# Own tokens' row scales by matmul, three weight slots moved, and a second warm-up batch, in a joined two-block kernel on 8 cores

**Trace summary.** How to read it: one execution, slowest core, us unless ns; L and a number is a source line. 1 busy time by engine, 2 the same in 40 slices (tenths; PEclk the granted TensorE clock), 3 DMA queues, 4 the chain that set the end, 5 groups by cost and what they waited for, 6 DMA issues and landing times.

```text
span 834.2 us, 12017 instructions; the slowest of 8 cores (830.1 to 834.2 us)
## 1 busy us (share of the span) xinstructions
PE 806.3 (97%) x4669; PEld 589.2 (71%) x4669; DVE 475.5 (57%) x1008; ACT 340.7 (41%) x671; POOL 41.0 (5%) x112
## 2 busy tenths in 40 slices
PE   7999999999999999999999999999999999979986
PEld 6887777777777788888864658999999396323321
DVE  4979999999888675687876882422200143011001
ACT  5476988888787743423223444100011010000100
POOL 2000000301030030000010000000000000000000
PEclk8999999999999999999999999999999999998887
DMA  8341454445534223323999425999999999999994
GB/s 243 98 130 51 104 124 102 126 102 118 109 104 100 88 89 101 101 72 101 326 337 332 149 76 167 332 348 282 293 301 323 290 324 344 321 343 321 331 332 167
DMA packets 49336, 168.95 MB, mean 203 GB/s; under 512 B 5632, under 2 KB 6912, under 8 KB 49280
## 3 DMA queue, kind: packets, MB, share of 16 engines
q1 hardware_dynamic: 46032, 158.81, 59.2%
q0 software_dynamic: 2240, 7.34, 5.4%
q10 hardware_dynamic: 1008, 2.03, 0.8%
HBM read 167.83 MB, written 0.33 MB: 202 GB/s over the span
## 4 chain that ended last, share of the span: by engine, by line
PE 82%; DVE 7%; DMA 6%; ACT 3%; issue 2%; SPq 0%; DVEq 0%
PE pb L1021 14%; PE pb L854 12%; PE pb L855 11%; PE pb L856 11%; PE pb L1029 10%; PE pb L1211 5%; DMA wb<-in_ffn_out 5%; PE pb L965 4%; PE pb L1158 2%; PE pb L1228 2%; PE pb L1100 2%; PE pb L1080 2%; PE pb L1110 1%; DVE CV L1820 1%; DMA H<-in_x 1%
## 5 line engine op out<-in xcount | busy, mean ns | idle before, releaser
L854 PE MATMUL pb<-XR,wr 128*128 128x512 f32 x344 | 141.6, 412 | 0.0
L855 PE MATMUL pb<-XL,wr 128*128 128x512 f32 x344 | 135.1, 393 | 0.0
L856 PE MATMUL pb<-XR,wl 128*128 128x512 f32 x344 | 135.0, 392 | 0.0
L1648 DVE TENSOR_TENSOR wl<-raw,wr 128x1024 fp32r<-128x1024 f32 (+1 forms) x60 | 72.1, 1202 | 25.2 <-ACT wr L1345 25.1
L1345 ACT ACTIVATE wr<-raw 128x1024 fp32r<-128x1024 f32 (+1 forms) x60 | 62.3, 1038 | 58.2 <-PE pb L856 55.6
L854 PEld LDWEIGHTS pb<-XR,wr 128*128 128x128 f32 x344 | 65.1, 189 | 16.5 <-issue 3.6
L1021 PE MATMUL pb<-XW,wb 128*128 128x130 f32 (+1 forms) x640 | 74.1, 275 | 2.4 <-DVE SG L2036 1.6
L856 PEld LDWEIGHTS pb<-XR,wl 128*128 128x128 f32 x344 | 65.0, 189 | 14.4
L1021 PEld LDWEIGHTS pb<-XW,wb 128*128 128x128 f32 x640 | 72.7, 190 | 3.1 <-DVE SG L2036 2.0
L855 PEld LDWEIGHTS pb<-XL,wr 128*128 128x128 f32 x344 | 65.3, 190 | 12.7 <-issue 0.2
L1820 DVE SCALAR_TENSOR_TENSOR CV<-U,vec,CV 128x512 f32<-128x512 f32 x72 | 54.1, 752 | 2.6
(11 more groups left out here) (420 smaller groups left out, 1260.9 us busy)
## 6 DMA issues: line engine op xcount, KB each, us to landing
raw<-in_ssm_in SPq DMA_DIRECT2D x40, 512.0 KB, 3.8
wb<-in_mix_rows SPq DMA_DIRECT2D x26, 512.0 KB, 5.5
wb<-in_ffn_in SPq DMA_DIRECT2D x24, 512.0 KB, 12.4
wb<-in_ffn_out SPq DMA_DIRECT2D x17, 512.0 KB, 15.4
wb<-in_ffn_a SPq DMA_DIRECT2D x17, 512.0 KB, 18.5
DB<-cum POOLq DMA_DIRECT2D x28, 256.0 KB, 5.0
wb<-in_mla_in SPq DMA_DIRECT2D x11, 512.0 KB, 11.0
raw<-in_ssm_out_a SPq DMA_DIRECT2D x8, 512.0 KB, 3.7
```

The costliest lines, as they stand in the source:

```text
L854: e.matmul(o, r, xr, start=first, stop=False)
L855: e.matmul(o, r, xl, start=False, stop=False)
L856: return e.matmul(o, l, xr, start=False, stop=last)
L1648: e.tensor_tensor(wl[j % NS][:, 0:width(j)], raw[j % NR][:, 0:width(j)], wr[j % NS][:, 0:width(j)].bitcast(F32), ALU.subtract).then_inc(s_ ...
```

**Old kernel.**

| what | value |
|---|---|
| median of 3 runs | 835.95 us (835.88 to 836.11) |
| profiled execution | 835.94 us, span 834.2 us on core 5 |
| spans of the 8 cores | 830.1 to 834.2 us |
| PE busy | 806.3 us, 97% |
| DVE busy | 475.5 us, 57% |
| ACT busy | 340.7 us, 41% |
| DMA | 168.95 MB, mean 203 GB/s |

**Task.**

```python
def first_block(x, positions, ...):
    cos, sin = rope_tables(positions)
    h = x
    h = h + mamba2_mixer(rms_norm(h, g_pre[0]), ...)
    k_nope, k_rope, v = mla_shared_kv(h, ...)      # rms_norm(h), down projection, norm, up
    h = h + mla_mixer(rms_norm(h, g_pre[1]), k_nope, k_rope, v, cos, sin, ...)
    return rms_norm(h, g_final)

def mla_mixer(h, k_nope, k_rope, v, cos, sin, w_in, g_q, w_uq, w_out):
    cq, gate = jnp.split(h @ w_in, [Q_LORA], axis=-1)
    q = (rms_norm(cq, g_q) @ w_uq)...
    o = causal_block_attention(...)
    return (o * jax.nn.silu(gate)) @ w_out

def second_block(x, ...):
    x = x + 0.5 * swiglu(rmsnorm(x, ffn1_norm), ffn1_w_in, ffn1_w_out)
    x = x + hybrid_mixer(rmsnorm(x, mix_norm), w_in, ...)
    x = x + 0.5 * swiglu(rmsnorm(x, ffn2_norm), ffn2_w_in, ffn2_w_out)
    return rmsnorm(x, final_norm)
```

**Patch.** Three things at once. A host-made table `window` (128 x 4 x 130, zeros and ones) is loaded into the second half of SG, and four matmuls of the broadcast column of roots with it give RSW directly; the `choose` of RSW is gone, and the root is computed after half of the `choose` of TBW. The gated attention output is written over SG instead of a tile of its own in H, so H[2048:3072] becomes a slot at AT_LATENT, with the unused end of after_xl; H[3072:] becomes one at AT_ATTENDED and SG one at AT_OUT, where it was one at AT_V. The total number of slots stays. And 16 matmuls of fp32r zeros (260 and 130 columns) follow the 13 warm-up matmuls.

```diff
@@ -44,13 +44,12 @@
 
 
 ONCE = [("mla_out", 0), ("mla_out", 1)]
-NB_EARLY, NB_SPLIT, NB_LATENT, NB_SCORED, NB_ATTENDED, NB_OUT, NB_V, NB_ROWS = 12, 10, 7, 4, 3, 2, 1, 1
+NB_EARLY, NB_SPLIT, NB_LATENT, NB_SCORED, NB_ATTENDED, NB_OUT, NB_ROWS = 12, 10, 9, 4, 3, 1, 1
 AT_LATENT = 13 + len(ONCE) + NB_EARLY + NB_SPLIT
 AT_SCORED = AT_LATENT + NB_LATENT + 8
 AT_ATTENDED = AT_SCORED + NB_SCORED
 AT_OUT = AT_ATTENDED + NB_ATTENDED + 6
-AT_V = AT_OUT + NB_OUT + 78
-AT_ROWS = AT_V + NB_V + 8
+AT_ROWS = AT_OUT + NB_OUT + 86
 F2 = [512, 512, 384]
 F2_ORDER = [0, 1, 2, 3, 11, 12, 13, 14, 4, 5, 6, 7, 15, 16, 17, 18, 8, 9, 10, 19, 20, 21]
 MLA_ORDER = [3, 4, 5, 6, 0, 1, 2, 7, 8, 9, 10]
@@ -479,18 +477,21 @@
     craw, CK = [craw0, craw1], tiles(ck, 2)
 
     WB += cut(hf_, 1024, 1024) + cut(rows[:, :], 1024, 1024) + cut(KV[:, 7 * S:], 1024, 1024, 1024)
+    WB += [hf_[:, 2048:3072], xlf[:, 3072:]]
     TBW, RSW, TQW, TAW, RQW, SVW, SSW, *QT = cut(small[:, :], *[W] * 12)
+
+    AT = SG[:, 4:8, :]
 
     VT = tiles(xrf, 4)
     *PP, EP, PT1, cq = cut(xlf, S, S, S, S, 4 * W, 3 * W)
     CQ = tiles(cq, 3)
-    og, sqc, PT0 = cut(hf_[:, 2048:], KT * W, 3 * W, 4 * W)
-    OG, SQC, PT = tiles(og, KT), cut(sqc, W, W, W), [PT0, PT1]
+    sqc, PT0 = cut(hf_[:, 3072:], 3 * W, 4 * W)
+    SQC, PT = cut(sqc, W, W, W), [PT0, PT1]
 
     hid, *gu = cut(xrf, FT * W, W, W, W, W)
     HID, GA, UP = tiles(hid, FT), gu[0:2], gu[2:4]
     R1W, RPW, RSB, RSM = TQW, TAW, RQW, RSW
-    WB += cut(KV[:, :], 1024, 1024, 1024) + [MK[:, :]] + cut(xlf[:, 1024:], 1024, 1024, 1024) + cut(hf_[:, 2048:], 1024, 1024)
+    WB += cut(KV[:, :], 1024, 1024, 1024) + [MK[:, :]] + cut(xlf[:, 1024:3072], 1024, 1024) + [hf_[:, 3072:]]
     WB += [flat(x)[:, 0:1024] for x in (SG, HW, XW)] + [ROWG[:, 0:1024]]
 
     SQ1, SQ2 = [*cut(xlf[:, 0:1024], *[W] * 7), CQR[:, 0, :]], [HID[:, FT - KT + n, :] for n in range(KT)]
...
@@ -681,8 +682,10 @@
     ring = Ring([4, 5, 6, 7, 0, 1])
     for i, n in enumerate(MLA_ORDER):
         bk.place(("mi", n), ring.next(), used("mla_in", n), (s_cqr, n + 1) if n < 3 else (s_sg, n - 2))
+        if i == 1:
+            bk.place("spread kvw", 3, (s_spread, spreads["kvw"] + 1), (s_rs, 2))
         if i == 2:
-            bk.place("spread kv", 3, (s_spread, spreads["kv"] + 1), (s_rs, 2))
+            bk.place("spread kv", 3, (s_spread, spreads["kv"] + 1), (s_rs, 3))
         if i == 8:
             bk.place("sum ck", 3, (s_sums, sums_no["ck"]), (s_sv, taken["ck"]))
         if i == 10:
@@ -943,6 +944,9 @@
             w.wait_ge(s_const, 2)
             for _ in range(WARM):
                 e.matmul(PB[7][:, 0:128], ones[:, :], ones[:, :], start=True, stop=True)
+            w.wait_ge(s_const, 8)
+            for n in (260, 130) * 6 + (130,) * 4:
+                e.matmul(PB[7][:, 0:n], CH[:, 0:128], CH[:, 0:n], start=True, stop=True)
 
         def step_sizes(t):
 
@@ -1057,6 +1061,13 @@
                 m.then_inc(s_unit, 1)
 
             def side(i):
+                if i == 1:
+                    o = opened("spread kvw")
+                    w.wait_ge(*rooted["kv"])
+                    w.wait_ge(s_pos, 32)
+                    for q in range(4):
+                        m = e.matmul(o[:, 0:W], RN[:, q:q + 1].to_broadcast([128, 128]), AT[:, q, :], start=q == 0, stop=q == 3)
+                    m.then_inc(s_spread, 1)
                 if i == 2:
                     spread("kv")
                 if i == 8:
@@ -1155,7 +1166,7 @@
                 out_units[n] = fetch("mla_out", n)
             for t in tiles:
                 w.wait_ge(s_ot, t + 1)
-                m = e.matmul(PB[bk.bank["mo", n]][:, 0:W], out_units[n][:, 128 * t:128 * t + 128], OG[:, t, :],
+                m = e.matmul(PB[bk.bank["mo", n]][:, 0:W], out_units[n][:, 128 * t:128 * t + 128], SG[:, t, :],
                              start=t == 0, stop=t == KT - 1)
             if KT - 1 in tiles:
                 m.then_inc(s_used, 1)
@@ -1469,6 +1480,10 @@
                 if u == 2:
                     w.wait_ge(s_zg, 16)
                     e.dma_start(X.bitcast(I32), dr["positions"]).then_inc(s_pos, 16)
+                if u == 4:
+                    w.wait_ge(s_pos, 16)
+                    w.wait_ge(s_ylo, 16)
+                    e.dma_start(AT, dr["window"]).then_inc(s_pos, 16)
                 if u == 6:
                     w.wait_ge(s_rotarg, 1)
                     e.activation(X, X, ACT.Sin)
@@ -1982,20 +1997,25 @@
             for _ in choose(lambda at, n: HW[:, 4:8, at:at + n], lambda tok, n: H[:, 4:8, tok:tok + n], s_sel):
                 pass
             w.wait_ge(s_rot, 1)
-            for _ in choose(lambda at, n: TBW[:, at:at + n], lambda tok, n: TB[:, tok:tok + n]):
-                pass
+            turned = choose(lambda at, n: TBW[:, at:at + n], lambda tok, n: TB[:, tok:tok + n])
+            for _ in range(4):
+                next(turned)
             root("kv")
+            for _ in range(4):
+                next(turned)
             for i, n in enumerate(MLA_ORDER):
                 if i == 0:
+                    w.wait_ge(*bk.full["spread kvw"])
+                    e.tensor_copy(RSW, PB[3][:, 0:W]).then_inc(s_rs, 1)
+                    w.wait_ge(s_rs, 2)
+                if i == 1:
                     row_scale("kv")
-                    w.wait_ge(s_rs, 2)
+                    w.wait_ge(s_rs, 3)
                     w.wait_ge(*whole("kv_down", 3))
                     for t in range(2):
                         e.tensor_tensor(craw[t], PB[t][:, :], RS[:, :], ALU.mult).then_inc(s_craw, 1)
-                    for _ in choose(lambda at, n: RSW[:, at:at + n], lambda tok, n: RS[:, tok:tok + n]):
-                        pass
+                if i == 2:
                     w.wait_ge(c.h, c.n)
-                if i == 2:
                     fold("ck", 1)
                     e.tensor_tensor(TQ[64:128, :], TB[64:128, :], RS[64:128, :], ALU.mult)
                     e.tensor_copy(TA[64:96, :], TB[96:128, :])
@@ -2108,7 +2128,7 @@
                     j = h // 2 - 1
                     w.wait_ge(*bk.full["o", j])
                     w.wait_ge(s_sgs, 8)
-                    e.tensor_tensor(OG[:, j, :], PB[7][:, 0:W], SG[:, j, :], ALU.mult).then_inc(s_ot, 1)
+                    e.tensor_tensor(SG[:, j, :], PB[7][:, 0:W], SG[:, j, :], ALU.mult).then_inc(s_ot, 1)
             a, b = cols["g_final"][0], cols["ffn1_norm"][0]
             e.tensor_tensor(gain2[:, :], vec[:, a:a + KT], vec[:, b:b + KT], ALU.mult).then_inc(c.up(), 1)
             for n in range(KT):
@@ -2463,12 +2483,15 @@
     edge = np.ones((128, 2), np.float32)
     edge[:, 0] = core > 0
     edge[:, 1] = core < N_CORES - 1
+    window = np.zeros((128, 4, W), np.float32)
+    for at, t in enumerate(tokens):
+        window[t % 128, t // 128, at] = 1.0
     own_in, other_in = own % (2 * T), other % (2 * T)
     ws = z["sgu_w_2"][0][:, own_in:own_in + T]
     ws = np.concatenate([ws[:, :, own_in:own_in + T], ws[:, :, other_in:other_in + T]], 2)
     bias = z["sgu_b_2"][0][:, own_in:own_in + T].reshape(2, 4, T).transpose(0, 2, 1).reshape(128, 4)
     parts = {**parts, "sel": sel, "edge": edge, "sgu_bt": bias}
```

More of the change, by code:

```diff
@@ L127, in slot_plan @@
     free = [(i, None) for i in range(NB_EARLY + NB_SPLIT)]
-    more = {AT_LATENT: NB_LATENT, AT_SCORED: NB_SCORED, AT_ATTENDED: NB_ATTENDED, AT_OUT: NB_OUT, AT_V: NB_V,
-            AT_ROWS: NB_ROWS}
+    more = {AT_LATENT: NB_LATENT, AT_SCORED: NB_SCORED, AT_ATTENDED: NB_ATTENDED, AT_OUT: NB_OUT, AT_ROWS: NB_ROWS}
     slots, last, count = [], [], len(free)
@@ L552, in build_in @@
     slot, before_unit = slot_plan(later_units)
-    starts = {0, *np.cumsum([NB_EARLY + NB_SPLIT, NB_LATENT, NB_SCORED, NB_ATTENDED, NB_OUT, NB_V,
+    starts = {0, *np.cumsum([NB_EARLY + NB_SPLIT, NB_LATENT, NB_SCORED, NB_ATTENDED, NB_OUT,
                             NB_ROWS]).tolist()}
     starts |= {slot[u + n] for u, n in ((AT_LATENT, NB_LATENT), (AT_ATTENDED, NB_ATTENDED), (AT_OUT, NB_OUT),
-                                        (AT_V, NB_V), (AT_ROWS, NB_ROWS))}
+                                        (AT_ROWS, NB_ROWS))}
     group, of_group = [], 2
@@ L591, in build_in @@
     conv_no = {n: i for i, n in enumerate(convs)}
-    spreads = {n: i for i, n in enumerate(("x", "g0", "g1", "g2", "g3", "kv", "ck"))}
+    spreads = {n: i for i, n in enumerate(("x", "g0", "g1", "g2", "g3", "kvw", "kv", "ck"))}
     sums_no = {n: i + 1 for i, n in enumerate(("x", "g0", "g1", "g2", "g3", "kv", "ck"))}
@@ L805, in _ @@
                 w.wait_ge(*used("mla_out", KT - 1))
-            if j == AT_V:
-                w.wait_ge(*used("mix_rows", 15))
             if j == AT_ROWS:
@@ L2470, in core_inputs @@
     parts = {**parts, "sel": sel, "edge": edge, "sgu_bt": bias}
-    return {**f, "mask": mask.reshape(128, 2 * S), "sgu_w": np.ascontiguousarray(ws.transpose(2, 0, 1)).reshape(128, -1),
```

(1 more changed line is left out.)

**Forecast.** With PE at 97% of the span, only its idle time, added work and the tail's weight stream could move the end. Gains of 0.1 + 1.5 + 1.6 = 3.2 us gave 832.8 us, range 831.2 to 835.4.

**After the run.** The kernel now needs 2.2% more time.

The changed kernel has a median of 854.09 us (850.13 to 897.28 in four runs; a fifth took 851.61). The kernel before has 836.03 us: 835.88, 835.95 and 836.11 us, and 947.93 us in a fourth run. The ratio is 1.0222 with a 95% interval of 1.0138 to 1.0306. So the changed kernel is slower here, though whether by 2% or more stays open; 832.8 us had been forecast. One sentence is needed to read these numbers: in every one of the five executions of the changed kernel at least one pair of cores (0 and 1, 2 and 3, 4 and 5, or 6 and 7) had a mean granted clock of 0.96 or less, the slowest core sets the time, and the ratio is taken over the two of them in which both halves of the chip took about equally long.

What follows compares the result with a forecast made beforehand.

Steps and rivals of the forecast that it cites:

- the first term of the sum: At the start, the second warm-up batch fills PE idle time, so the first tiles may lose their half clock: 0.1 us gained.
- the premise: Whole kernel: with PE at 97% of the span, only its idle time, added work and the tail's weight stream move the end.
- The way to slower: At the start, warm PE idles before 16 us, its clock falls later, new matmuls wait, slot worth nothing: 837.8 us; slower 0.08.
- The row scales: Latent stage: VectorE's picking goes and 2.4 us of PE waits with it; eight passes add 0.9 us; net gain 1.5 us.
- The slots: Tail: SG filled 80 units earlier keeps one 0.524 MB unit of lead, taking 1.6 us off the wait for weights.

**Why the prediction was wrong on the time, and close on two of its terms.**

The forecast was 832.8 us, 3.2 us faster; measured were 854.09 us on the median, ratio 1.0222 (1.0138 to 1.0306).

**The main cause** is a cut of the granted clock that comes, in many executions, with the second warm-up batch. In the profiled execution cores 6 and 7 are at a granted clock of 0.81 from about 20 to 176 us; they begin the MLA projection 20 us after core 5 (423.90 and 423.60 against 403.30 us) and end at 848.9 and 848.0 us, while the other six end at 826.2 to 830.2 us. With the batch taken out of the changed kernel, and nothing else, six executions of six took 835.1 to 836.5 us, 3.1 us less than the kernel before on the same chip (839.03 us), while the whole changed kernel on that chip was cut in three of five, up to 950 us. With the batch made of matmuls of ones in float32 instead, five of seven were cut, four of them at 854 to 855.5 us. So it isn't the format of the first batch; what the two share is some 2 us more of matmuls in the idle stretch (2.04 us for the first batch, 2.17 us for the ones). Over three jobs 10 of 27 executions with a second batch took 850 to 873 us and none of 39 without one.

This has its limits. The batch isn't shown to be enough by itself: added alone to the kernel before it gave three cuts in ten, only one of them, 872.85 us, of the short kind. Long cuts, of 897 us or more, come without it as well: 6 of 39 executions, the kernel before among them with 947.93 us, and three of five of the kernel with the row scales alone. On another chip, where every execution of every kernel took over 900 us, a second batch brought no loss.

How the batch leads to the cut stays open. With it all eight cores are at 1.00 at 9 to 11 us, where each core of the kernel before is partly at 0.50. That this early fall spares the kernel before is a guess that was not tried apart from the batch, and it doesn't hold in general: on the chip where all were slow, without the batch, a core was at 0.50 from 11 to 15 us and at 0.81 by 21 us. Nor does a held clock always bring the cut, as cores 2 and 3 of the profiled execution were at 1.00 from 9 us on and were not cut before the tail.

The Trainium skill ("TensorE: Matmul & The Clock Gate", Part 1, "Seeing it yourself") describes a peak-current limiter that takes a die to 13/16 of its clock once three of its cores run dense matmuls. The 0.81 of this trace agrees with that figure. In its reach the measurement differs, and decides here: one pair of cores was cut, with the other pair of its die at a mean of 0.993 and 0.997.

**The step that failed** is the first term of the sum, the second batch: "the first tiles may lose their half clock", counted as 0.1 us, together with the premise that only PE's idle time, its added work and the last weights can move the end. The premise leaves out that PE's existing work can itself take longer. At 0.81 it did: core 6 ran 586 matmuls from 25 to 165 us, where before it ran 662, and lost 20 us by it. As a gain the term was sized rightly: added alone, the batch left the uncut executions at a ratio of 1.0004 (0.9994 to 1.0015). The first tile does wait for the split halves of x, as was said. Core 6 now waits 1.96 us for them and resumes at 15.65 us:

```profile
15.65 0.50 PE L855 MATMUL pb<-XR,wr 128*128 128x512 f32 x1 [1.96 <-DVE XL L1681]
```

A granted clock of 0.81 could be seen before: the kernel before has it from 760 to 800 us, a window that was read for its GB/s and not for its clock. It did little harm there, as that stretch waits for weights. At 20 us there is nothing to hide it, since PE is busy throughout (140.00 of 140 us).

**The way to slower** that was named had PE run out of x before 16 us and then fall in clock, for an estimated 1 us, for which no row was given. That happened, on some cores, and cost about twice as much: core 4 is at 0.62 from 15 to 19 us, begins the projection 2.0 us after core 5 and ends at 830.2 us, the last of the six, against 826.2 us. In the uncut profiled execution of the same kernel two cores fell as late and began it at 406.09 and 405.87 us, the others at 403.12 to 404.48 us. The slowest core sets the time, so this fits the batch having gained nothing alone. The fall that decided was another one, ten times as dear.

**The row scales**, forecast as 2.4 us of waits gone and 0.9 us of passes come, 1.5 us net, came out as said. The waits went from 2.4 to 0.2 us, eight passes were added (1.06 us from first start to last end), and the stage from the first projection matmul to the first one of the values went from 25.01 us (404.04 to 429.05) to 23.19 us (403.30 to 426.49), 1.8 us less, on core 5. The kernel with this part alone gained 1.9 us in two uncut executions.

**The slots**, forecast at 1.6 us, are about right in size. They weren't measured alone. Row scales and slots gain 3.1 us together on one chip and row scales 1.9 us on another, which leaves 1.2 us; on that other chip the changed kernel with the batch of ones took 834.93 and 835.10 us uncut, 3.8 us less than the kernel before, which leaves 1.8 us. The windows bear the mechanism out as far as they go: between 460 and 520 us, where the queues idled, they move 153 GB/s instead of 125, and from 520 to 560 us 310 instead of 332, so that about half of the early lead is given back by then; SG is first filled at 520 us instead of 662 us.

Changed kernel, core 5:

```profile
460.00:520.00 60.00, 57.48 (x413) 39.83 (x412) 38.84 (x125) 27.93 (x82) 0.00 (x0) 1.00 0.45 153
520.00:560.00 40.00, 40.00 (x359) 40.00 (x359) 15.60 (x56) 5.30 (x14) 0.00 (x0) 1.00 0.96 310
```

Kernel before, core 5:

```profile
460.00:520.00 60.00, 57.42 (x415) 39.34 (x414) 40.88 (x131) 28.55 (x85) 0.00 (x0) 1.00 0.40 125
520.00:560.00 40.00, 40.00 (x359) 40.00 (x359) 15.05 (x54) 6.02 (x17) 0.00 (x0) 1.00 0.98 332
```

So row scales and slots together gave the 3.1 us that was summed for them, and the part that was counted as almost nothing cost 20 us on a pair of cores.

**What to carry to other kernels.**

A warm-up is worth only what the engine behind it can use: where the first tiles wait for data anyway (1.96 us on core 6), a colder TensorE costs little, and here a warmer one was followed on one pair of cores by a granted clock of 0.81 for some 155 us. In a kernel that runs on all cores, look at every core's clock, not the slowest core's mean, and count how many executions have a core at a lowered one; the uncut ones alone would have called this change 0.4% faster. When a change joins parts, give each its own sign: this one's row scales and slots are worth keeping, without the batch.

**What the runs showed of the hardware.**

The granted clock has a third level in these traces, 0.81, beside 0.50 and 1.00. It comes over both cores of a pair at about the same time, and the other pair of the die can stay near 1.00 (cores 4 and 5 at a mean of 0.993 and 0.997, cores 6 and 7 at 0.942 and 0.943). It can go again under the same load: cores 6 and 7 are back at 1.00 from 180 to 185 us, with PE busy for all 5 us.

The fall to 0.50 is another matter and comes over single cores. When PE had waited for x until about 15 us, core 4 was at 0.62 from 15 to 19 us while core 5 stayed at 1.00, and it was 2.0 us late at the projection.

Chips differ widely. The unchanged kernel took 836.03, 839.03 and 838.73 us on the median in three jobs and 921.87 us in a fourth, where its executions of 904 to 936 us had mean clocks of 0.83 to 0.93. There the kernel before with the batch alone took 904.73 us, and executions under 906 us were 10 of 15 with a second batch and 4 of 19 without: where every execution is slow, the batch brings no loss that shows, and perhaps a gain.
